# Attention over a paged cache: the sample group's output computed transposed, head by head, in place of a wide product, a staging tile and transposes

## What was changed

The value product of a sample item is done per head and transposed: the head's 128 columns of values are the stationary operand (two pages of 128 cached rows, then the 64 new rows), and the 8 columns of the transposed probabilities that belong to the head (stride 8) are the moving one. The result is already 128 x 64 with head h in columns 8h to 8h+7, so one copy of VectorE moves it to Y. The second bank P, the staging tile, the transposes R and their evictions go. Waits on P and R become waits on O.

```diff
 KEYS = [P0, P0 + TT, TP]
 NKEYS = PAST + NS
 CSLOTS = 4
-TLAG, OLAG, RLAG = 2, 4, 5
+TLAG, OLAG = 2, 4
 NP = 3
...
     for n in range(-1, len(ITEMS) + OLAG):
         if n >= OLAG:
             k.add(("O", n - OLAG), 8)
-            if n - OLAG in SAMPLE:
-                k.add(("P", n - OLAG), 8)
...
-        if n - RLAG in SAMPLE:
-            k.add(("R", n - RLAG), 8)
...
-    OS = place("sample_out", [NS, D], cell=c)
...
         for bb in (4, 5):
             computed(sp, ("kc", bb, 3))
-            computed(sp, ("P", SAMPLE[bb]))
+            computed(sp, ("O", SAMPLE[bb]))
...
                 if bb >= CSLOTS:
-                    computed(g, ("P", SAMPLE[bb - CSLOTS]) if kv else ("kc", bb - CSLOTS, 3))
+                    computed(g, ("O", SAMPLE[bb - CSLOTS]) if kv else ("kc", bb - CSLOTS, 3))
...
+            name = ("O", n)
+            begin(pe, name)
             pe.wait_ge(cache_loaded[1][x % CSLOTS], 16 * PAGES * (x // CSLOTS + 1))
-            for hf, kind in enumerate("OP"):
-                cols = slice(hf * 512, hf * 512 + 512)
-                product((kind, n), NS, [(PTS[:, n % 2, j, :], CACHE[:, x % CSLOTS, 1, j, cols]) for j in range(2)]
-                        + [(PTS[0:NS, n % 2, 2, :], VN[0:NS, 0, cols])])
-
-        def sample_out(n):
-            name = ("R", n)
-            begin(pe, name)
-            moved(pe, ("O", n))
-            moved(pe, ("P", n))
             for h in range(H):
-                last = pe.transpose(ps(name, 128, h * (NS - 1), h * (NS - 1) + NS), OS[:, h * 128:(h + 1) * 128], IDENT[0:NS, 0:NS])
+                cols = slice(h * 128, h * 128 + 128)
+                for j in range(3):
+                    lhsT = CACHE[:, x % CSLOTS, 1, j, cols] if j < 2 else VN[0:NS, 0, cols]
+                    k = 128 if j < 2 else NS
+                    last = pe.matmul(ps(name, 128, h * DS, (h + 1) * DS), lhsT=lhsT, rhs=PTS[0:k, n % 2, j, h:NS:H], start=j == 0, stop=j == 2)
             done(name, last)
...
-            if n - RLAG in SAMPLE:
-                sample_out(n - RLAG)
...
         for n in range(len(ITEMS) - 8, len(ITEMS)):
-            moved(pe, ("R" if n in SAMPLE else "O", n))
+            moved(pe, ("O", n))
...
-            m = n - OLAG
-            if m in SAMPLE:
-                if m > SAMPLE[0]:
-                    computed(act, ("R", m - (SAMPLE[1] - SAMPLE[0])))
-                out_of(("O", m), OS[:, 0:512], ps(("O", m), NS, 0, 512))
...
-                    if x:
-                        computed(v, ("R", SAMPLE[x - 1]))
-                    out_of(("P", m), OS[:, 512:D], ps(("P", m), NS, 0, 512))
+                    out_of(("O", m), Y[:, :, x * DS:(x + 1) * DS], ps(("O", m), 128, 0, NS).rearrange("p (h s) -> p h s", h=H))
...
-            m = n - RLAG
-            if m in SAMPLE:
-                x = SAMPLE.index(m)
-                out_of(("R", m), Y[:, :, x * DS:(x + 1) * DS], ps(("R", m), 128, 0, 512).rearrange("p (h s e) -> p h s e", h=H, s=DS)[:, :, :, 0])
```

## What the kernel has to compute

```python
def fox_sample_attn(q, k, v, logf, ck_pool, cv_pool, cl_pool, page_table):
    kp = ck_pool[page_table].reshape(DB, -1, N_HEADS, HEAD_DIM)
    vp = cv_pool[page_table].reshape(DB, -1, N_HEADS, HEAD_DIM)
    ...
    p = jax.nn.softmax(jnp.concatenate([s_past, s_new], axis=-1), axis=-1).astype(v.dtype)
    return jnp.einsum('bhqk,bkhd->bqhd', p[..., :P], vp) + jnp.einsum('bhqk,bkhd->bqhd', p[..., P:], v)

# DB = 8 sequences, 8 query rows each, P = 256 cached rows, N_HEADS = 8, HEAD_DIM = 128
ms = fox_sample_attn(...).reshape(DB, S, D_MODEL) @ fox_w_o[l]
```

## The kernel as it stood

| | before |
|---|---|
| median of 3 | 2330.33 us (2329.47 to 2338.75) |
| the profiled execution | 2329.47 us, span 2327.5 us |
| TensorE matmul busy | 2151.2 us (92%), 11999 instructions |
| TensorE weight load busy | 1919.5 us (82%) |
| VectorE busy | 1369.3 us (59%) |
| ScalarE busy | 431.8 us (19%) |
| GpSimd busy | 900.0 us (39%) |
| mean granted clock of the span | 0.961 |
| attention, 1232 to 1384 us: TensorE, VectorE, ScalarE busy | 150.3, 48.4, 32.9 of 152.0 us, granted clock 0.97 |

### Profiler output for the unedited kernel

The page is one execution under the profiler, slowest core; times in us unless marked ns, Lnnn a source line. Parts: engine busy times, 40 slices in busy tenths (PEclk is TensorE's granted clock), DMA queues, the critical chain, the costliest instruction groups (busy, mean ns, idle before and its releaser), DMA issues. The chain is left out here.

```text
span 2327.5 us, 30806 instructions
## 1 busy us (share of the span) xinstructions
PE 2151.2 (92%) x11999; PEld 1919.5 (82%) x11999; DVE 1369.3 (59%) x2887; ACT 431.8 (19%) x1209; POOL 900.0 (39%) x810
## 2 busy tenths in 40 slices
PE   7899999769999999998989999999696998999994
PEld 5559999769999999994545546999595998999994
DVE  2537487769995555543123323757776998554546
ACT  1501211026640000000102210121113662000000
POOL 2001554567774334310021000154457776333332
PEclk9899999889999999998989999999898999999997
DMA  6230888678889999974442133098777888999995
GB/s 208 103 135 12 316 319 326 267 280 260 264 265 402 408 409 409 409 300 144 149 151 75 53 131 141 1 355 330 272 292 256 288 282 300 409 409 409 408 409 212
DMA packets 180384, 615.03 MB, mean 264 GB/s; under 512 B 19860, under 2 KB 21908, under 8 KB 179984
## 3 DMA queue, kind: packets, MB, share of 16 engines
q1 hardware_dynamic: 101392, 327.75, 37.5%
q0 software_dynamic: 78848, 285.31, 33.1%
HBM read 608.77 MB, written 4.22 MB: 263 GB/s over the span
## 5 line engine op out<-in xcount | busy, mean ns | idle before, releaser
L849 PE MATMUL bank<-x_transposed,expert_rows 128*128 128x208 f32 (+1 forms) x4096 | 711.7, 334 | 0.0
L878 PE MATMUL bank<-act,expert_rows 128*128 128x208 f32 (+1 forms) x4096 | 698.0, 334 | 11.7 <-DVE act L1551 11.4
L878 PEld LDWEIGHTS bank<-act,expert_rows 128*128 128x128 f32 x4096 | 697.1, 191 | 12.4 <-DVE act L1551 11.7
L849 PEld LDWEIGHTS bank<-x_transposed,expert_rows 128*128 128x128 f32 x4096 | 693.2, 191 | 0.3 <-issue 0.2
L1503 DVE SCALAR_TENSOR_TENSOR x_nat<-gathered_rows,gather_w,x_nat 128x1024 f32<-128x1024 f32 x256 | 328.8, 1284 | 298.9 <-DMA gathered_rows<-peer_v,gather_idx 298.0
L1495 DVE CUSTOM_DVE_ANT_0 gathered_rows<-gathered_rows,x_nat 128x1024 f32<-128x1024 f32 x256 | 329.7, 1297 | 194.8 <-DMA gathered_rows<-peer_u,gather_idx 194.3
L647 POOL DMA_INDIRECT gathered_rows<-peer_v,gather_idx x256 | 242.8, 948 | 392.4 <-DVE x_nat L1503 370.4
L647 POOL DMA_INDIRECT gathered_rows<-peer_u,gather_idx x256 | 266.6, 1041 | 227.9 <-DVE u_dot_x L1495 129.0
L632 POOL TENSOR_TENSOR hit<-hit,top_idx_f 128x1024 f32<-128x1024 f32 (+2 forms) x24 | 58.4, 2432 | 446.5 <-DVE hit L1468 446.5
L653 POOL TENSOR_TENSOR hot_a<-hot_a,slots_t 128x512 f32<-128x512 f32 x100 | 175.4, 1756 | 57.9 <-DVE hot_a L1541 57.8
L820 PE MATMUL bank<-x_transposed,peer_w_q 128*128 128x128 f32 (+2 forms) x1024 | 148.0, 305 | 3.7 <-ACT x_transposed L1025 3.7
(11 more groups left out here) (246 smaller groups left out, 1647.4 us busy)
## 6 DMA issues: line engine op xcount, KB each, us to landing
expert_rows<-peer_u_t SPq DMA_DIRECT2D x256, 512.0 KB, 5.1
expert_rows<-peer_v SPq DMA_DIRECT2D x256, 512.0 KB, 8.1
peer_w_q<-peer_w_q SPq DMA_DIRECT2D x8, 2048.0 KB, 18.0
fox_w_in<-fox_w_in SPq DMA_DIRECT2D x6, 2048.0 KB, 7.9
rg_w_in<-rg_w_in SPq DMA_DIRECT2D x4, 2048.0 KB, 17.3
rg_w_out<-rg_w_out SPq DMA_DIRECT2D x1, 4096.0 KB, 12.7
gathered_rows<-peer_u,gather_idx POOLq DMA_INDIRECT x256, 6.9
gathered_rows<-peer_v,gather_idx POOLq DMA_INDIRECT x256, 11.2
```

The source lines that it names most:

```text
L849: last = pe.matmul(ps(name, 128, 0, TDS[layer]), lhsT=EXP[slot][:, c * 128:c * 128 + 128], rhs=XT[:, c, N0:N0 + TDS[layer]], start=c == 0, ...
L878: last = pe.matmul(ps(name, 128, 0, TDS[layer]), lhsT=EXP[slot][:, c * 128:c * 128 + 128], rhs=ACTS[:, b, 0:TDS[layer]], start=b == 0, sto ...
```

## On the chip

New time over old: 1.0257, so slower.

| | before | after |
|---|---|---|
| median | 2332.57 us (4 runs, 2329.47 to 2338.75) | 2393.57 us (4 runs, 2392.13 to 2394.02) |
| ratio | | 1.0257, 95% interval 1.0233 to 1.0281 |
| span of the profiled execution | 2327.5 us | 2392.6 us |
| first cached-key transpose to the first transpose behind the output projection | 1209.36 to 1427.82, 218.5 us | 1216.59 to 1490.48, 273.9 us |
| time at half clock from 1200 us to that point, from windows of 1 us | 31 us | 150 us |

The account below looks back on a forecast made before the run. The prediction took TensorE, busy 150.3 of 152 us in the attention stretch, as the bound. From 2330 us it took 9 us for cheaper value products and added 14 us for clock falls: 2335 us, within 2315 and 2356 us.

Parts of the forecast that it names:

- The saving of 1.1 us an item: Sample items' value product: 48 short passes at 5.3 us replace wide passes and transposes at 6.4 us; 9 us less over eight.
- Four more falls of 6.8 us: TensorE's clock behind the cached-key transposes: about four more falls to half, 3.4 us lost each, 14 us added.
- The rival of the prediction: Attention: 320-column score products keep the clock full, falls stay three; 2321 or 2315 us. Faster by over 0.5%: 0.24.
- its own 0.09 us a pass: Value product, in the rival: short passes run at the transposes' 0.09 us each, giving 2315 us.
- VectorE and ScalarE were off the path: Attention: fewer evictions and no staging tile save no time; DVE and ACT, 48.4 and 32.9 of 152 us, have room.

## Looking back

### Why the prediction was wrong

The prediction gave 2335 us, 2315 to 2356 us at the outside; the kernel took 2393.57 us. The direction of its sum was right and its largest term, 14 us for the clock, four times too small.

**The cause.** TensorE's clock. In the attention it stood at half of 2.4 GHz for 150 us and not for 31 us, while the profile shows TensorE busy throughout. 119 us more at half clock are at most 60 us lost, since the same work takes half the time at full clock. It is some 5 us less, as 63 us of the time at half clock lie in the passes of 8 columns, and those took 1.74 and not 2 times as long there (1.48 against 0.85 us a head). 4 us come from the longer value product at full clock. Together that is about 59 us, against 55 us between the traces' attention stretches, 61 us between the medians, and 56 to 59 us if the three medians of seven runs stand for the kernel before (2335.0 to 2338.0 us). Everything in the stretch pays, not the changed passes alone: the 16 score passes of 320 columns took 6 to 7.4 us in an item, where seven of eight items had taken 4.5.

**Why the clock fell.** The 48 passes of an item each load 128 columns of weights and then stream 8 columns, so the array streams for an estimated 0.01 us of each pass of 0.11 us or more (by the 0.43 us of a pass of 512 columns), for 9 to 12 us on end. That this is the main cause, and not the number of passes and weight loads alone, rests on four measurements. With the same 48 passes and loads streaming 128 or 192 consecutive columns the time at half clock went from 150 us to 85 and 58 us, and the kernel from 2393.6 us to 2378 and 2384 us although it did 16 and 24 times the streaming and an item took 8.4 and 11.0 us at full clock instead of 6.8. In these two kernels no fall began in a value product, and the eight that were under way at its start ended within it; with 8 columns a pass five of the eight falls began in the value product, the other three just ahead of it, in the transposes of the cached keys or the prompt items' small products, and none ended before the thin passes did. With the products of seven of the eight heads left out (and the eighth's at 64 columns a pass; one run) it went to 65 us. And in the changed kernel's own trace, a stage later, the query projection runs passes of 128 columns with a 128x128 load each for 14 us on end, more of them per microsecond than the value product has (here TensorE's busy time, passes and granted clock in three windows of 4 us):

```profile
1496.00:1500.00 4.00, 4.00 (x38) 1.00 0.00 0
1500.00:1504.00 4.00, 4.00 (x39) 1.00 0.01 4
1504.00:1508.00 4.00, 4.00 (x38) 1.00 0.00 0
```

38 and 39 passes in 4 us at a clock of 1.00; the value product had at most 28 in 4 us at full clock by its 0.85 us for six. What the runs do not give is a clean split: the kernel before with its product cut into 48 passes of 128 columns also lost clock (75 us at half, 31 of them in one fall that began in the prompt items' small products), and with the wide passes gone and next to nothing in their place it was 65 us against 31. With 64 columns the clock was no better than with 8 (177 us at half), and why it was not stays open.

The Trainium skill, in "TensorE: Matmul & The Clock Gate", section "What's actually happening", has a clock gate with two levels that is set by how busy the engine has lately been. This trace agrees on the two levels, as its windows show 0.50, 1.00 and mixtures; with "busy" as the profile counts it, it does not: 4.00 of 4.00 us busy at 1300 to 1308 us, and 0.50 all the while.

**The saving of 1.1 us an item**, which the prediction took from short passes at the pace of their weight loads (5.3 us against 6.4), was a cost of 0.4 to 0.5 us. A pass on like rows did come at 0.11 us (in the timeline four loads took 0.52 us, the last of them 0.19), as forecast from the prompt items' loads. What the sum left out is the change between products on 128 rows and on 64 rows, twice a head, at about 0.1 us each. With 64 columns a pass and every other head in reverse order, which halves the changes, two heads took 1.62 instead of 1.90 us and the kernel 11.6 us less, of which up to 7 us can be the clock's. As to the 0.11 us itself, the Trainium skill's same page, section "LDWEIGHTS (loading the stationary operand)", has a load take its columns over 1.2 GHz, which would be 107 ns for 128. At full clock the trace agrees on the pace, with such loads 0.11 us apart, though one load by itself shows as 0.19 us; at half clock they are 0.21 us apart and last 0.28 us or more, and there the measurement decides.

**Four more falls of 6.8 us**, 14 us in all, was the step that failed most. The measured term is 55 to 60 us: eight falls where there had been three, and 133 us at half clock in them against 14, so 17 us each. The prediction saw that the thin passes stand where the clock had fallen before, and that the long ones which had brought it back would be gone. But it took the length of a fall from one fall of before (1289.6 to 1296.5 us, which began among the prompt items' small products, 1.2 us ahead of the transposes of the cached keys), and that one ended within the wide passes. Without them a fall prolongs itself: at half clock the 48 passes took 11.7 us instead of 6.8 (1.48 us a head against 0.85), which makes the thin stretch longer still, and the clock came back only within the score passes behind it or, after the last item, in the output projection. It fell in all eight items, for 10 to 27 us.

**The rival of the prediction**, that the score products keep the clock up and 2315 to 2321 us come out (by its own 0.09 us a pass the lower end is 2313), is ruled out twice: the clock fell ahead of them in all seven items that have scores behind their product, and with the scores put directly ahead of the value product the kernel took 2426 us, with 212 us at half.

**What was right**: VectorE and ScalarE were off the path and stayed there, with TensorE busy for 278 of 290 us and 8.7 of the 12 idle ones ahead of the first transposes, as before; the staging tile, its evictions and the transposes were worth no more than TensorE's 0.7 us an item.

### What to carry to other kernels

Count for TensorE not only the time of its passes but how much of it they stream. Here a form that cut the arithmetic by giving each weight load 8 columns in place of 512 turned a full array into one that waited for weights, and the clock's fall taxed all that followed, the score passes too (up to 7.4 us against 4.5). Before such an exchange compare the length of the thin stretch, at half clock, with what will bring the clock back behind it, and prefer the operand with many columns as the moving one. Read the granted clock beside the busy time: here the busy share rose from 92% to 93% while the kernel got 61 us slower.

### What was not expected of the hardware

- A moving float32 operand read at a stride of 8 floats, each set of 8 columns repeated, took 0.51 us for 256 columns at full clock and 0.53 at half, where consecutive columns take 0.43 us for 512 at full clock. In the changed kernel this does not show, with 8 columns a pass.
- A change between products on 128 rows and products on 64 rows cost 0.1 to 0.14 us, with 8 and with 64 columns a pass.
- In none of eight items did the clock come back while passes of 8 columns ran, for 5 to 12 us at half clock. With 128 and 192 consecutive columns it came back during them in all eight cases; with 128 columns and loads of 64 in the cut kernel it did in two of three.
- More streamed work made the kernel faster: 128 consecutive columns a pass in place of 8 took 2378 us and not 2394 us.
